# Attention scores on 128 rows: each key group kept twice, with zeros in the other group's half

**Profiler page.** The page is one execution under the profiler, slowest core; times in us unless marked ns, Lnnn a source line. Parts: engine busy times, 40 slices in busy tenths (PEclk is TensorE's granted clock), DMA queues, the critical chain, the costliest instruction groups (busy, mean ns, idle before and its releaser), DMA issues. The chain is left out here.

```text
span 2732.2 us, 37663 instructions
## 1 busy us (share of the span) xinstructions
PE 2642.7 (97%) x13717; PEld 2229.7 (82%) x13717; DVE 1945.4 (71%) x3096; ACT 1065.1 (39%) x1703; POOL 1304.8 (48%) x622
## 2 busy tenths in 40 slices
PE   8999999999999999999999999998999899999997
PEld 6888887655788887878787799998999878888886
DVE  5445242687854446589777288798999788898998
ACT  4322321455233223342224233344666634444443
POOL 4444452211444444454134367773232367777774
PEclk9999999999999999999999999999999999999999
DMA  5444342111334444332012255566999999999995
GB/s 194 146 141 147 105 167 64 51 59 66 112 122 148 145 146 146 107 108 70 16 55 87 85 170 164 169 225 257 392 389 386 381 359 387 386 387 383 385 392 199
DMA packets 176704, 539.31 MB, mean 197 GB/s; under 512 B 14416, under 2 KB 80080, under 8 KB 154448
## 3 DMA queue, kind: packets, MB, share of 16 engines
q1 hardware_dynamic: 87920, 306.23, 33.4%
q0 software_dynamic: 18432, 134.23, 12.3%
q10 hardware_dynamic: 70240, 97.46, 10.1%
HBM read 482.28 MB, written 55.57 MB: 197 GB/s over the span
## 5 line engine op out<-in xcount | busy, mean ns | idle before, releaser
L358 POOL TENSOR_TENSOR ring_low<-ring,ring_high 128x1024 fp32r<-128x1024 f32 x323 | 800.2, 2478 | 977.9 <-ACT ring_high L318 973.3
L318 ACT ACTIVATE ring_high<-ring 128x1024 fp32r<-128x1024 f32 x354 | 374.1, 1057 | 637.0 <-PE ps L415 485.7
L413 PE MATMUL ps<-u,ring_high 128*128 128x512 f32 (+1 forms) x1504 | 566.5, 377 | 19.8 <-DVE u L520 10.0
L415 PE MATMUL ps<-u,ring_low 128*128 128x512 f32 (+1 forms) x1504 | 560.3, 373 | 0.0
L414 PE MATMUL ps<-u,ring_high 128*128 128x512 f32 (+1 forms) x1504 | 560.2, 373 | 0.0
L358 POOL TENSOR_TENSOR ring_low_more<-ring,ring_high_more 128x1024 fp32r<-128x1024 f32 x103 | 260.9, 2536 | 160.9 <-ACT ring_high_more L318 160.7
L413 PEld LDWEIGHTS ps<-u,ring_high 128*128 128x128 f32 x1504 | 284.3, 189 | 64.0 <-POOL ring_low L641 9.9
L414 PEld LDWEIGHTS ps<-u,ring_high 128*128 128x128 f32 x1504 | 284.5, 189 | 40.3 <-issue 1.4
L415 PEld LDWEIGHTS ps<-u,ring_low 128*128 128x128 f32 x1504 | 284.1, 189 | 39.7
L2868 POOL DMA_INDIRECT fetched_rows<-in_peer_uv,fetch_index x128 | 155.6, 1216 | 181.7 <-DVE ps L2888 138.1
L3495 DVE TENSOR_TENSOR expert_product<-group_acts,group_weights 128x384 f32<-128x384 f32 x128 | 166.5, 1301 | 57.3 <-issue 39.3
(11 more groups left out here) (476 smaller groups left out, 5299.0 us busy)
## 6 DMA issues: line engine op xcount, KB each, us to landing
ring<-in_peer_u SPq DMA_DIRECT2D x128, 512.0 KB, 4.4
ring<-in_peer_uv SPq DMA_DIRECT2D x128, 512.0 KB, 8.3
ring<-in_ffn_gu SPq DMA_DIRECT2D x88, 512.0 KB, 3.5
ada_weights<-in_ada_w SPq DMA_DIRECT2D x48, 512.0 KB, 4.1
ring<-in_ffn_down SPq DMA_DIRECT2D x48, 512.0 KB, 3.5
expert_acts<-kept_acts ACTq DMA_DIRECT2D x128, 192.0 KB, 4.8
expert_weights<-weight_stage ACTq DMA_DIRECT2D x24, 1024.0 KB, 8.0
group_acts<-expert_acts ACTq DMA_DIRECT2D x15, 1536.0 KB, 11.1
```

The lines of the kernel that those rows point to most:

```text
L318: act.activation(k.highs[p], k.ring[:, s], ACT.Copy).then_inc(k.high_ready[p].sem, 1)
L358: pool.tensor_tensor(k.lows[p], k.ring[:, s], k.highs[p].bitcast(F32), ALU.subtract)\
L413: pe.matmul(out, k.highs[p][:, w], high, start=first, stop=False)
L415: last = pe.matmul(out, k.lows[p][:, w], high, start=False, stop=final)
```

**Starting point.**

- median of 3 runs: 2735.52 us (2732.3 to 2738.65)
- the profiled execution: 2734.05 us, span 2732.2 us
- granted TensorE clock, mean of the span: 0.984
- TensorE busy over the span: 97%
- projection stage, 405 to 505 us: busy: TensorE 97.69, VectorE 30.83, ScalarE 20.44, GpSimd 25.94 us
- attention stage, 505 to 664 us: busy: TensorE 154.07, VectorE 131.80, ScalarE 89.28, GpSimd 28.41 us
- granted clock in the attention stage: 0.96 in its first 40 us, then 1.00

**Task.**

```python
q = q.reshape(B, S, G, R, D)              # G = 2 key groups, R = 4 heads each, D = 64
s = einsum('bqgrd,bkgd->bgrqk', q, k) * D ** -0.5
p = softmax(where(mask, s, -inf))
o = einsum('bgrqk,bkgd->bqgrd', p, v)     # 128 queries at a time, keys up to the diagonal
# selected branch: 8 blocks of 64 keys, top 16 of them: all keys of the past
# window branch: window 512, the same keys; sliding branch: window 128, one key head, a sink in the softmax
```

**Patch.** The three key tiles get a second tile each, in places of `proj` whose first content is used up by then: the own tile keeps group 0 on partitions 0 to 63 and has zeros on 64 to 127, the second has zeros on 0 to 63 and group 1 on 64 to 127. VectorE's addition at the end of the rotation is split into two of 64 partitions for these tiles, and GpSimd writes the zeros with two memsets for each pair, after later chunks of the projection. A score matmul then takes the whole query tile, 128 rows, with one of the two key tiles.

```diff
+SECOND_KEYS = {KSL: KCA, KWN: KCB, SK: VSL}
@@ Projection.split_low
         for j in range(4, PROJ):
             stream.low_chunk(pool, 0, j)
+            t = j - 5
+            if t in SECOND_KEYS:
+
+                pool.wait_ge(self.spared.sem, t - VSL + 1)
+                pool.wait_ge(self.k.low_ready[j % PARTS].sem, self.k.low_ready[j % PARTS].at(j // PARTS + 1))
+                step(pool.memset(self.proj[HD:P, t], 0.0))
+                step(pool.memset(self.proj[0:HD, SECOND_KEYS[t]], 0.0))
@@ Projection.vector
             if t <= SVG:
                 ins = dve.tensor_copy(self.vtok[:, t - VSL], spare(t).rearrange("p (b n) -> p b n", b=QT))
+            elif t <= SK:
+                own, other = slice(0, HD), slice(HD, P)
+                dve.tensor_tensor(proj[own, t], proj[own, t], spare(t)[own], ALU.add)
+                ins = dve.tensor_tensor(proj[other, SECOND_KEYS[t]], proj[other, t], spare(t)[other], ALU.add)
             else:
                 ins = dve.tensor_tensor(proj[:, t], proj[:, t], spare(t), ALU.add)
@@ attend, score
-                    for g in range(2):
-                        rows = slice(HD * g, HD * (g + 1))
-                        q = proj[rows, (SQ0 if kind == 2 else Q0) + j, qt * P:(qt + 1) * P]
-                        mm = pe.matmul(k.ps[:, 2 * b + g, 0:count * P], q,
-                                       proj[rows, (KSL, KWN, SK)[kind], first * P:(qt + 1) * P], start=True, stop=True)
+                    q = proj[:, (SQ0 if kind == 2 else Q0) + j, qt * P:(qt + 1) * P]
+                    own = (KSL, KWN, SK)[kind]
+                    for g, keys in enumerate((own, SECOND_KEYS[own])):
+                        mm = pe.matmul(k.ps[:, 2 * b + g, 0:count * P], q, proj[:, keys, first * P:(qt + 1) * P],
+                                       start=True, stop=True)
                     mm.then_inc(scored.sem, 1)
```

**Effect.** Change in run time: +0.26%.

The changed kernel takes 2738.96 us (median of 19 runs, 2732.28 to 2746.03) where the kernel before takes 2732.30 us (19 runs, 2726.5 to 2739.05): ratio 1.0026, 95% interval 1.0017 to 1.0035, about 7 us slower. Its profiled execution has a span of 2735.1 us at a mean granted clock of 0.985. That is only 2.9 us above the 2732.2 us of the profile before, though the attention stage alone grew by about 7 us: the 19 runs of either kernel lie up to 13 or 14 us apart, and these two also differ outside the stage (the first scores come 1.1 us earlier in the changed kernel, and from the end of the stage to the end it takes 3.1 us less). So the loss is read from all runs together, and where it arises from distances inside the stage.

A forecast was written before the change was run, and what follows sets the result against it. The prediction took TensorE to bound the attention stage, with VectorE second. Serial products add 23 us, closed holes return 20 us, fills and additions count nothing: +3 us, so 2738.5 us, range 2732 to 2746.

The forecast's parts named there:

- slower by over 0.2%: Whole kernel: the slower outcome, chance 0.25; its strongest way was VectorE limiting the 256-column units, +11 us, 2746.5 us.
- within 0.2%: Whole kernel: time changes by no more than 0.2% either way, chance 0.68.
- Forecast for a steady unit: Attention stage, net change per unit: +0.43 us at 512 columns, +0.2 at 384, nothing at 256, -0.2 at 128.
- serial products: Attention score blocks: the two groups' products run in series, adding 0.85, 0.64, 0.43, 0.21 us by width, 23 us in all.
- the hole goes in all 48 units: Attention stage, around each score block: 0.42 us lost to changing between full and half rows vanishes, 20 us back.
- The zero fills and split additions: Projection stage, on GpSimd (busy 26 of 100 us) and VectorE (31 of 100): counted as nothing.
- The 20 units of 256 columns: Attention stage: VectorE is the limit, gains nothing from the closed hole, waits 0.4 us longer per unit; +11 us, 2746.5 us.

The follow-up runs named there:

- only the preparation: Changed kernel with key tiles still kept twice, zero fills and split additions included, but score products on their own 64 rows again; 2731.27 us, ratio 0.9991.

**Why the kernel became slower, and what the prediction had right.**

The prediction said: almost no change, +3 us, 2738.5 us, with 0.25 for slower by over 0.2%. The kernel takes 2738.96 us, but against a kernel before that measured 2732.30 us, so the loss is about 7 us (ratio 1.0026, 1.0017 to 1.0035). The way and the mechanism were right; the size was off by more than a factor of two, and "within 0.2%" was not the outcome by the median ratio, though the interval reaches down to it. That the time itself came out 0.5 us from the forecast is luck: the forecast was added to 2735.52 us, the median of 3 runs before, and 19 runs gave 2732.30 us; the lower start made up for the loss that was missing.

**The main cause.** Two score products on 64 rows each ran side by side on TensorE, because one lay on rows 0 to 63 and the other on rows 64 to 127. On 128 rows, zeros included, they run one after the other. With both products of the kernel before merely put on the same 64 rows, the 512-column block grew from 1.13 to 1.98 us, the attention stage by 18.8 us and the kernel from 2734.96 to 2753.51 us (ratio 1.0059, 1.0039 to 1.0080). The change pays that and gets a smaller sum back, since a block on all 128 rows joins the full-row matmuls around it without the hole of 0.4 us that a change of rows costs: the attention stage of the changed kernel is 11.6 us shorter than that of the kernel with both products on the same rows, and so 7.2 us longer than before, which matches the measured loss of about 7 us. The Trainium skill says in "TensorEngine Tiling (Array Packing)", section "Tiling Modes", that tiles operate independently and that changing the tiling mode drains TensorE. The traces here agree with the first, with 0.85 us. For the second they show the hole of 0.4 us around a half-row block among full-row matmuls, also where its two products run one after the other, and that it is gone on full rows; that a drain is what fills it they do not show.

**Per unit, the forecast held.** Forecast for a steady unit: +0.43 us at 512 columns, +0.2 at 384, 0 at 256, -0.2 at 128. Measured from start to start: 3.52 to 3.97 (+0.45), 2.86 to 3.11 (+0.25), 2.44 to 2.48 (+0.04), 2.23 to 2.05 (-0.18). The loss grows with the columns, the gain does not: with full rows for 384 and 512 columns alone, the attention stage became 6.27 us longer, with full rows for 128 columns alone 0.47 us shorter, and with full rows everywhere 7.23 us longer.

**The terms that were mis-sized.** The prediction took 0.85 us per 512 columns for serial products and 0.42 us for the hole and gave both to each of the 48 units: 23 us lost, 20 us back. From unit 4 on, where the clock is the same in all traces, that is 22 us and 18.5 us for 44 units. There 18.8 us of serial products appeared, and only 11.6 us came back from the holes. The step that was most wrong is thus "the hole goes in all 48 units". Unit by unit, the forecast for these 44 units is +3.4 us and the measured sum +7.2 us; three things make up the difference of 3.8 us:
- Around the products with the values, which use 64 columns of the array and not 128, part of the hole stays. From their start to the scores it is 1.87 us in both kernels, so the 0.10 us that other units gain between transposes and scores is not gained (one such unit went from 8.11 to 8.66 us, where +0.45 was due); and from the scores to the second projection matmul it is 2.05 instead of 1.95 us. With ten such pairs of units in the stretch this is about 1.9 us.
- Every fourth unit starts a new gate chunk and waits for ScalarE to empty its bank. There the wait hides what the scores cost, and in the 128-column units nothing was gained: they went from 2.68 to 2.68 us and from 2.82 to 2.92 us. These two units leave out about 0.5 us of the forecast gain. With both products on the same rows the same two units lost nothing either, so this wait also hides serial products.
- The size of the terms: a steady unit came out 0.02 us (128 and 512 columns), 0.04 us (256) and 0.05 us (384) above the forecast, which is some 1.5 us over the 44 units.

This division is read from the traces; no run tried one of the three by itself.

**What was counted as nothing was nothing.** The zero fills and split additions: with them and half-row scores the ratio was 0.9991 (0.9979 to 1.0003). The 20 units of 256 columns, where VectorE waiting longer for scores was to cost up to 0.4 us each, lost 1.26 us in all. VectorE's waits for scores did grow, from 14.5 to 26.0 us, but TensorE stayed the limit: it was busy 117.95 of the 119 us from 545 to 664 us before and 118.85 after.

**What to carry to other kernels.**

Two fp32 matmuls that contract over 64 rows and lie on different halves of the partitions cost here about as much as one; padding them to 128 rows doubled the time that they stream. Against it weigh the fixed cost of going from full rows to half rows and back, by the distance of starts and not by busy time: here it was 0.4 us, equal to one fp32 product of 256 columns, so padding could pay only below that width. At 128 columns a steady unit did become 0.18 us shorter, but that was too little to show in the kernel's time. And count the gain only where the neighbours on both sides are in the full mode and nothing else holds the unit.

**What was not expected of the hardware.**

The start of the stage differs between traces because of the granted clock, whatever the kernel. In the kernel before, the changed one and the two with half-row scores in the 128-column units (only the preparation, and full rows for 384 and 512 columns) the clock of the window 495 to 515 us was 0.90 or 0.91: for some three microseconds matmuls of 512 columns follow each other at 0.43 us instead of 0.23, as at the lower level of 1.2 GHz. In the kernels with full rows for 128 columns only and with both products on the same rows it was 1.00. TensorE idles before the first score blocks, 1.06 and then 1.67 us in the kernel before and 1.06 and 1.45 us in the changed one. The shorter idle time is not what kept the clock up: the changed kernel idles 1.45 us like the two kernels at 1.00 and still fell to the lower level. Why two of the six traces stayed at the upper level is open.

The changed kernel and the one with full rows for 128 columns only run the same instructions on TensorE in these first units. From the first scores to those of unit 4 the one took 8.21 us and the other 6.78 us (the kernel before 8.35 us), so the clock alone makes 1.4 us. A single profile can so differ by over 1 us in a stage that an edit does not slow at all; this is why the table starts at unit 4.

The same holds just ahead of the stage. From the ninth rotation matmul to the first scores the kernel before took 505.79 - 484.67 = 21.12 us and the changed one 504.68 - 484.89 = 19.79 us, while matmuls of 512 columns stood 0.43 us apart from 490.4 to 495.5 us in the former and from 489.9 to 493.3 us in the latter.
